# Order of the last two units, places of the weight chunks and one turn in a hybrid block kernel on eight cores

## What was changed

In the last group C's unit is computed ahead of B's, with all its passes; B's passes are then ordered `h_lo`, `h_hi`, low part, each of the first two telling with `hlo_spent` that its tensor is spent. Buffers are taken into use at these points: `whi`'s first at C's high pass, the four of `h_lo` and `whi`'s second during B's passes, the four of `h_hi` at its end. `ORDER` and `UNITS`, the sums' banks and the lists of ACT and DVE follow. Apart from that, `x1_turn(0)` moves ahead of the last chunk of w_o. The diff, without the changes of `convolution` and `conv_c` to the numbers of the banks:

```diff
-RING, MORE, MID, HALF, FREED = 17, 4, 10, 4, 6
+RING, MORE, MID, HALF, FREED = 17, 4, 10, 6, 4
...
-        order += [i + 2, i + 7, i + 1, i + 3] + branches(g, 0) + [i, i + 4, i + 5, i + 6] + branches(g, 1)
+        order += [i + 2, i + 7, i + 1, i + 3] + branches(g, 0) + ([i, i + 4] if g < 7 else [i + 4, i]) + [i + 5, i + 6] + branches(g, 1)
...
-DONE_LAST = DONE[I_LAST - G_STEP + 4]
+DONE_LAST = DONE[I_LAST - G_STEP]
...
-UNITS += [I_GRP + G_STEP * g + n for g in range(GROUPS) for n in (2, 7, 0, 4)]
+UNITS += [I_GRP + G_STEP * g + n for g in range(GROUPS) for n in ((2, 7, 0, 4) if g < 7 else (2, 7, 4, 0))]
...
         if n == DONE_LAST - 2 + RING + MORE + MID:
-            queue = [RING + MORE + MID + m for m in range(HALF)] + queue
+            queue = [RING + MORE + MID] + queue
+        if n == DONE_LAST + RING + MORE + MID:
+            queue = [RING + MORE + MID + m for m in range(1, HALF)] + queue
         if n == DONE_LAST + RING + MORE + MID + HALF:
             queue = [RING + MORE + MID + HALF + m for m in range(FREED)] + queue
...
-        more_at += [h_at + 4 * D * n for n in range(4, 8)]
-        more_at += [split_at + 4 * D * n for n in (0, 1)] + [h_at + 4 * D * n for n in range(4)]
+        more_at += [split_at] + [h_at + 4 * D * n for n in range(4, 8)] + [split_at + 4 * D]
+        more_at += [h_at + 4 * D * n for n in range(4)]
...
                     elif place >= RING + MORE + MID:
-                        sp.wait_ge(hlo_spent, 1)
+                        sp.wait_ge(hlo_spent, 1 if place == RING + MORE + MID else 2 if place < RING + MORE + MID + HALF - 1 else 3)
...  (ACT)
-                conv(g, 2)
-                high(n + 2)
+                if g < 7:
+                    conv(g, 2)
+                    high(n + 2)
...
                 act.wait_ge(chunk_done, DONE[i + 4])
-                A(c_low[:, 0:EXT], acc(p + 3)[:, EXT:2 * EXT], ACT.Copy).then_inc(c_copied, 1)
-                conv_th(g, 2)
-                high(n + 3)
+                A(c_low[:, 0:EXT], acc(p + (3 if g < 7 else 2))[:, EXT:2 * EXT], ACT.Copy).then_inc(c_copied, 1)
+                if g < 7:
+                    conv_th(g, 2)
+                    high(n + 3)
                 act.wait_ge(c_summed, g + 1)
                 A(c_th[:], c_own[:], ACT.Tanh).then_inc(c_tanh, 1)
+                if g == 7:
+                    conv(7, 2)
+                    conv_th(7, 2)
...  (DVE)
+                if g == 7:
+                    conv_c(7)
+                    conv_c_silu(7)
                 conv(g, 2)
                 if g == 7:
                     x_scaled(7, 0)
...
-                conv_c(g)
+                if g < 7:
+                    conv_c(g)
...
                 silu(g, 2)
-                conv_c_silu(g)
+                if g < 7:
+                    conv_c_silu(g)
...  (PE)
-            def last_units(ib, pb, ic, pc):
-
-                free(pb)
-                number_b, b_hi, b_lo = parts(ib)
-                for k in range(KT):
-                    for n, part in enumerate((h_hi, h_lo)):
-                        T.matmul(acc(pb)[:], b_hi[:, k * P:(k + 1) * P], part[:, k, :], start=(k == 0 and n == 0), stop=False)
+            def last_units(ic, pc, ib, pb):
+
                 free(pc)
                 number_c, c_hi, c_lo = parts(ic)
+                pe.wait_ge(wlo_ready, number_c + 1)
                 for k in range(KT):
                     mm = T.matmul(acc(pc)[:, 0:2 * EXT].rearrange("p (a t) -> p a t", a=2), c_hi[:, k * P:(k + 1) * P], h_ext[:, :, k, :],
                                   start=(k == 0), stop=False)
                 mm.then_inc(hlo_spent, 1)
+                for k in range(KT):
+                    mm = T.matmul(acc(pc)[:, 0:EXT], c_lo[:, k * P:(k + 1) * P], h_ext[:, 0, k, :], start=False, stop=(k == KT - 1))
+                mm.then_inc(chunk_done, 1)
+                free(pb)
+                number_b, b_hi, b_lo = parts(ib)
                 pe.wait_ge(wlo_ready, number_b + 1)
+                for part in (h_lo, h_hi):
+                    for k in range(KT):
+                        mm = T.matmul(acc(pb)[:], b_hi[:, k * P:(k + 1) * P], part[:, k, :], start=(k == 0 and part is h_lo), stop=False)
+                    mm.then_inc(hlo_spent, 1)
                 for k in range(KT):
                     mm = T.matmul(acc(pb)[:], b_lo[:, k * P:(k + 1) * P], h_hi[:, k, :], start=False, stop=(k == KT - 1))
                 mm.then_inc(chunk_done, 1)
...
-                    last_units(i, p + 2, i + 4, p + 3)
+                    last_units(i + 4, p + 2, i, p + 3)
...
                         if b == 0 and kb == 0:
                             pe.wait_ge(mf_ready, half + 1)
+                        if half == 1 and b == 1 and kb == 1:
+                            x1_turn(0)
                         own_acc(I_WO + 4 * half + 2 * b + kb, P_WO + b, mf, 4 * half + 2 * kb, half == 0 and kb == 0, half == 1 and kb == 1)
...
-            x1_turn(0)
```

More of the change, by code:

```diff
@@ L483, in convolution @@
         def convolution(g, n):
-            return ((2 * g, 0, 2, P_GRP + 4 * g), (2 * g + 1, 1, 7, P_GRP + 4 * g + 1), (16 + g, 2, 0, P_GRP + 4 * g + 2))[n]
+            return ((2 * g, 0, 2, P_GRP + 4 * g), (2 * g + 1, 1, 7, P_GRP + 4 * g + 1), (16 + g, 2, 0, P_GRP + 4 * g + 2 + g // 7))[n]
         def group_heads(g):
@@ L1151, in conv_c @@
                 tile = 24 + g
-                p = P_GRP + 4 * g + 3
+                p = P_GRP + 4 * g + 3 - g // 7
                 dve.wait_ge(c_copied, g + 1)
@@ L1861, in _, with x1_turn @@
             ssm_chunks(15, 16)
+            def x1_turn(half):
+                pe.wait_ge(x1_ready, half + 1)
+                for j in range(2):
+                    mm = T.transpose(bank[2 + half][:, j * P:(j + 1) * P], x1[:, QTR * half + j * P:QTR * half + (j + 1) * P], ident)
+                mm.then_inc(x1_turned, 1)
             for half in range(2):
@@ L1870, in _ @@
                             mix_turn(1)
[L1872 to L1876, removed]
             def n_sum(n):
```

## The computation

```python
h = rms_norm(x, g_norm_mix)
proj = h @ w_in
z, xbc, dt_raw, q, kv, att_g, mix_g = jnp.split(proj, SPLIT_POINTS, axis=-1)
xbc = jax.nn.silu(causal_dwconv(xbc, conv_w, conv_b))
xs, bm, cm = jnp.split(xbc, [D_INNER, D_INNER + SSM_GROUPS * SSM_STATE], axis=-1)
y = ssd_chunked(xs, dt, a, bm, cm) + d_skip * xs        # 8 groups of 4 heads
y = rms_norm(y * jax.nn.silu(z), g_ssm_norm)            # by group
y_ssm = y @ w_ssm_branch
o_c, o_s, o_w = nsa_sweep(...)                          # three branches of attention
y_att = (gate[0] * o_c + gate[1] * o_s + gate[2] * o_w) @ w_attn_branch
mixed = g_ssm * y_ssm + g_att * y_att                   # gates: sigmoid of mix_g
x = x + mixed @ w_o
h = rms_norm(x, g_norm_mlp)
x = x + jnp.square(jax.nn.relu(h @ w_up)) @ w_down
return rms_norm(x, g_norm_final)
```

## Where the time went without the edit

| | us |
|---|---|
| median of 3 runs | 462.23 (461.32 to 463.01) |
| the profiled execution | 463.68 |
| its span, slowest core (core 1) | 461.6 |
| spans of cores 0 to 7 | 454.2, 461.6, 454.9, 458.3, 454.3, 458.6, 455.7, 458.4 |
| PE busy on core 1 | 450.0 (97%) |
| PE weight loads | 338.8 (73%) |
| DVE busy | 247.6 (54%) |
| ACT busy | 175.7 (38%) |
| read from HBM by core 1 | 102.67 MB |

### Profiler output for the unedited kernel

The page is one execution under the profiler, slowest core; times in us unless marked ns, Lnnn a source line. Parts: engine busy times, 40 slices in busy tenths (PEclk is TensorE's granted clock), DMA queues, the critical chain, the costliest instruction groups (busy, mean ns, idle before and its releaser), DMA issues.

```text
span 461.6 us, 7491 instructions; the slowest of 8 cores (454.2 to 461.6 us)
## 1 busy us (share of the span) xinstructions
PE 450.0 (97%) x3016; PEld 338.8 (73%) x3016; DVE 247.6 (54%) x477; ACT 175.7 (38%) x314; POOL 10.5 (2%) x25
## 2 busy tenths in 40 slices
PE   8999999999999999999999999999999999999985
PEld 8877777888877877777787778777877755566642
DVE  0678773653477769568667665476566531110000
ACT  4744631554545436444444434343335120000001
POOL 0320000000000000000000000000000000000000
PEclk9999999999999999999999999999999999999996
DMA  7999836543865145144335499996885799999991
GB/s 209 283 329 340 284 102 225 197 168 140 250 203 183 47 138 182 48 165 154 108 126 177 122 297 332 339 320 206 256 272 157 263 312 342 333 327 305 352 339 30
DMA packets 30273, 103.41 MB, mean 224 GB/s; under 512 B 3408, under 2 KB 5232, under 8 KB 30240
## 3 DMA queue, kind: packets, MB, share of 16 engines
q1 hardware_dynamic: 28352, 101.45, 67.5%
q0 software_dynamic: 384, 0.78, 0.9%
q10 hardware_dynamic: 1504, 0.72, 0.6%
HBM read 102.67 MB, written 0.26 MB: 223 GB/s over the span
## 4 chain that ended last, share of the span: by engine, by line
PE 89%; DMA 7%; DVE 2%; SPq 1%; ACT 1%; issue 1%; DVEq 0%
PE bank L1467 23%; PE bank L1414 22%; PE bank L1417 11%; DMA raw<-in_weights 7%; PE bank L1491 7%; PE bank L1496 3%; PE bank L1624 2%; PE bank L1695 2%; PE bank L1644 2%; PE bank L1507 2%; PE bank L1667 2%; PE bank L1683 2%; PE bank L1631 2%; PE bank L1429 1%; PE bank L1425 1%; PE bank L1402 1%
## 5 line engine op out<-in xcount | busy, mean ns | idle before, releaser
L1414 PE MATMUL bank<-h_both,whi 128*128 128x512 f32 x432 | 106.1, 398 | 0.0
L1414 PEld LDWEIGHTS bank<-h_both,whi 128*128 128x128 f32 x432 | 79.1, 188 | 20.1 <-issue 3.2
L1136 DVE SCALAR_TENSOR_TENSOR grp<-bank,vec,grp 128x511 f32<-128x511 f32 (+2 forms) x72 | 53.9, 748 | 49.3 <-ACT grp L729 47.6
L900 DVE TENSOR_TENSOR raw_low<-raw,whi 128x1024 fp32r<-128x1024 f32 x53 | 64.4, 1219 | 27.6 <-ACT whi L600 27.5
L600 ACT ACTIVATE whi<-raw 128x1024 fp32r<-128x1024 f32 x53 | 55.7, 1054 | 29.7 <-PE bank L1496 26.9
L1417 PE MATMUL bank<-h_both,raw_low 128*128 128x512 f32 x216 | 53.6, 390 | 0.0
L1417 PEld LDWEIGHTS bank<-h_both,raw_low 128*128 128x128 f32 x216 | 40.6, 188 | 8.6
L729 ACT ACTIVATE grp<-bank,vec 128x512 f32<-128x512 f32 x24 | 18.7, 778 | 62.3 <-issue 39.7
L1467 PE MATMUL bank<-raw,h_own 128*64 128x256 f32 x320 | 39.8, 387 | 0.0
L1467 PE MATMUL bank<-raw,uf 128*64 128x256 f32 x256 | 31.5, 405 | 2.1 <-DMA raw<-in_weights 2.1
L1491 PE MATMUL bank<-whi,h_both 128*128 128x512 f32 x128 | 31.8, 401 | 0.0
(11 more groups left out here) (269 smaller groups left out, 537.7 us busy)
## 6 DMA issues: line engine op xcount, KB each, us to landing
raw<-in_weights SPq DMA_DIRECT2D x188, 512.0 KB, 10.5
x_all<-in_x SPq DMA_DIRECT2D x4, 512.0 KB, 7.9
raw<-in_weights SPq DMA_DIRECT2D x2, 256.0 KB, 18.5
cst<-in_consts POOLq DMA_DIRECT2D x1, 278.0 KB, 8.1
mask<-in_consts POOLq DMA_DIRECT2D x1, 256.0 KB, 9.2
g_final<-in_g_final ACTq DMA_DIRECT2D x2, 128.0 KB, 10.9
x_own<-in_x ACTq DMA_DIRECT2D x2, 128.0 KB, 9.2
w<-in_w POOLq DMA_DIRECT2D x1, 192.0 KB, 10.5
```

The costliest lines, as they stand in the source:

```text
L900: V.tensor_tensor(w_lo[:], arrival(UNITS[n])[0][:], w_hi[:].bitcast(F32), ALU.subtract).then_inc(wlo_ready, 1)
L1136: ins = V.scalar_tensor_tensor(grp[:, j, back:S], acc(p)[:, 0:S - back], vec[:, tap:tap + 1], grp[:, j, back:S], ALU.mult, ALU.add)
L1414: T.matmul(acc(p)[:], w_hi[:, k * P:(k + 1) * P], part[:, k, :], start=(k == 0 and n == 0), stop=False)
```

## On the chip

Faster: a run takes 0.52% less time than it did.

| | us |
|---|---|
| before, median of 20 runs | 462.27 |
| changed, median of 20 runs | 459.90 |
| ratio, 95% interval | 0.9948 (0.9936 to 0.996) |
| profiled execution, changed | 459.01 |
| spans of cores 0 to 7, changed | 454.6, 455.9, 457.1, 454.1, 454.5, 456.2, 456.6, 454.4 |

The change makes the kernel 0.5% faster, 2.4 us by the medians; 458.4 was predicted, with 457.0 to 461.2 around it. (The ratio leaves out executions in which a whole die was disturbed.)

The account below looks back on a forecast made before the run. Core 1's last weights bound the kernel: 463.68 - 2.2 (landing) - 2.7 (clock) = 458.8 for the profiled execution. The median was put at 458.4, own range 457.0 to 459.8, stated range to 461.2.

Parts of the forecast that it names:

- What bounds the kernel: End of core 1, the slowest: arrival of the last weight chunks, with a wait and half clock behind it.
- The weights still end it: Core 1 after the change: weights allow 451.2 us at the last square, TensorE without waits 449.7.
- The hole and its filling: Core 1's nearly idle DMA at 360 to 362 us is filled because buffers come free sooner.
- The landing: Last weight chunks on core 1 arrive 2.2 us sooner, the middle of bounds 1.5 and 2.9.
- Core 0's 387 GB/s: Core 0's rate in 360 to 364 us, read as one core moving alone; used for the landing's lower bound.
- From 384 us on: Core 1's DMA windows are full from there, at 341 GB/s, the rate used to price the hole.
- On a core such as core 0 ... that is the whole gain: Cores not waiting for weights gain only TensorE's 1.05 us, which moves no slowest core.
- the second rival: DMA in 354 to 376 us: memory gives no more, weights land at most 0.5 us sooner, median 461.7; chance 0.12.
- 1 to 1.5 us: Wait for weights left on core 1 after the change, at granted clock 1.00 to the end.
- TensorE's 1.05 us: Idle removed on every core: 0.55 us before the cb matmuls, 0.50 before the first hf matmuls.
- The clock's 2.7 us: Core 1's last matmuls ran at half clock behind the weight wait; keeping full clock saves about 2.7 us.
- the first rival: End of a core: the remaining weight wait still halves the clock, so only 2.2 us is won, median 460.0; chance 0.14.

Follow-up runs that it names:

- late places: Changed kernel, its first SyncE issue on the new places held until the middle of B's h_hi pass: 461.23 us, 0.9992 of the kernel before.
- the places alone: Kernel before with B's h_lo pass first, then C's high pass, freeing h_lo's four places 1.9 us sooner: 0.9966, then 0.9977 in a second measurement.
- second profile of the changed kernel: Changed kernel measured again without any edit: 457.86 us, 0.9949 of the kernel before.
- the three sets: The three groups of follow-up measurements, each beside the kernel before on the same chip; its medians there: 461.11, 460.29 and 460.23 us.
- the kernel before with the own chunks first: Kernel before with the last group's own chunks i+1 and i+3 ahead of unit i+7, in loads and TensorE's list: 460.26 us, 0.9999.

## Afterwards

### Why the prediction was right, and where its size was off

**What bounds the kernel: right for the kernel before.** Order and turn with late places give 0.9992, the turn alone 0.9993, the places alone 0.9977; a hole 2.7 us longer costs 3.2. For the changed kernel "The weights still end it" holds in the first profile (core 2 waits 1.4 us) and not in the second, where the slowest cores wait for none.

**The hole and its filling: right.** The issue came at 355.54 (355.7 predicted), and the share in 360 to 362 went from 0.06 to 0.96.

**The landing, 2.2 us: about right.** On core 1 the last wait for weights ended 449.99 - 354.75 = 95.2 us after the start of the two units, and ends 447.08 - 354.40 = 92.7 after it now; on the core that is now the slowest, 448.38 - 354.96 (its C unit's start) = 93.4. Core 1 was the latest of the cores before, though: over all cores that wait ahead of this same chunk, the wait ended 94.2 to 95.2 us after that start before (four cores) and ends 92.6 to 93.4 after it now (seven), 1.8 us by the means. Two readings behind the 2.2 were wrong. Core 0's 387 GB/s "while core 1 stood", or "alone", is 360 in 360 to 362, when core 1 stood, and 414 in 362 to 364, when core 1 moved 303; and the rate of the full queue is not 341 "From 384 us on" but 311 in 408 to 428.

```profile
360.00:362.00 2.00, 2.00 (x19) 1.14 (x18) 1.66 (x3) 0.45 (x2) 0.00 (x0) 1.00 0.95 360
362.00:364.00 2.00, 2.00 (x19) 1.41 (x19) 1.73 (x4) 0.63 (x1) 0.00 (x0) 1.00 1.05 414
```

**"On a core such as core 0 ... that is the whole gain": wrong in the profile of the result.** Core 0 went from 454.2 to 454.6 us and now waits 0.6 us for weights. Its rate in 360 to 364 fell from 387 to 299 GB/s. That the early core paid for the late one, as the second rival has it, fits this but isn't shown. In the second profile of the changed kernel core 0 waits for none, and the whole gain is there: 448.90 - 17.25 = 431.65 us from TensorE's first unit to the last sums, where it needed 449.37 - 16.39 = 432.98. The wait of "1 to 1.5 us" on core 1 was 0.9 in the first profile and nothing in the second.

**TensorE's 1.05 us: slightly too small.** 34.11 to 32.85 is 1.26 us on core 1: 0.67 up to the cb matmuls (13.06 to 12.39 us after the start of the units; 0.55 predicted) and the rest, 0.59, on the way to hf (0.50 predicted). Alone none of it showed in the time. With the places early no core waits, and then it counts: 0.9977 for the places against 0.9948 for all is 1.3 us, what the table of TensorE's times gives (433.0 to 431.7). The two ratios come from different chips, and no run has the new order of B and C with the places of the early run.

**The clock's 2.7 us: the term that was mis-sized.** "463.68 - 2.2 - 2.7 = 458.8" comes close to the profiled execution of the changed kernel (459.01). But 462.23 - 2.2 - 458.4 = 1.6 us of the term were carried into the median. Without it the median comes to 462.23 - 2.2 = 460.0, and 459.90 was measured: just outside the forecast's own range, 457.0 to 459.8, and the number of the first rival. The stated range held because it took that rival in, and not because its mechanism came: in the profile the clock is 1.00 on every core to the end of its last weight chunk. That 2.2 alone meets the median so closely is partly luck, as the landing and TensorE share the gain differently in the two profiles.

The record has the mean clock of each core in other executions. In the 51 of the kernel before that count beside the three sets, that of the slowest core was below 0.995 in one (0.993, 463.2 us); in the execution I read it was 0.991. A price that one execution showed was taken for one that most executions pay. Its 1.45 us above the median was the sign; the prediction named it and took off 0.4 of it. Two limits remain: the twenty executions behind 462.27 have no clock on record, and a mean also counts the clock behind the last matmul, so it doesn't prove a drop. Nor is the price surely gone: the changed kernel's longest counted execution (462.02 us) has 0.993 on its slowest core, and one with the places alone has 0.991 (463.54 us).

**The first rival's condition was wrong too.** It took the length of the wait for what drops the clock. In the kernel before with the own chunks first, core 0 waits as long as core 1 did in the earlier trace rows, and the clock stays at 1.00 behind it; one window:

```profile
448.36 1.08 PE L1467 MATMUL bank<-raw,uf 128*64 128x256 f32 x8 [1.85 <-DMA raw<-in_weights]
449.63 1.08 PE L1467 MATMUL bank<-raw,uf 128*64 128x256 f32 x8 [0.19 <-DMA raw<-in_weights]
```

```profile
450.00:451.00 1.00, 1.00 (x12) 0.53 (x8) 0.00 (x0) 0.00 (x0) 0.00 (x0) 1.00 0.09 35
```

So a wait of 1.9 us can drop the clock and need not. What decides between the two isn't settled here.

### What to carry to other kernels

Where a long stretch ends on its weight stream, look for the last moment at which the stream stood idle, and for the buffer whose release ended that idle time; in this kernel that release set the end, and filling a hole before it gained nothing. Work saved on the compute engine behind it counts only once the stream is ahead; then the slowest core is the one that began last. And a price seen in one profiled execution, such as a dropped clock, goes into a forecast of the median only as often as other executions pay it.

### What the runs showed of the hardware

The rate of full DMA engines isn't one number. At a share of 0.99 to 1.00 core 1 moved 293 GB/s in 364 to 376, 341 in 384 to 408 and 311 in 408 to 428 before, and 330, 324 and 339 in the changed kernel. The other seven cores show the same: in 384 to 408 they went from 339 to 343 down to 310 to 327, in 408 to 428 from 312 to 316 up to 334 to 342. The slow stretches lie elsewhere when the hole is gone; what makes them isn't known, and no run here was made for it. For 2 us core 0 reached 414 GB/s while core 1, by its own times, moved 303. Whether a core gets more because its neighbour idles isn't shown.

A core's lateness can be settled early. In each profile the cores without a wait for weights need the same time from TensorE's first unit to the last sums within 0.2 us, while that first unit begins up to 3.3 us apart (16.13 to 19.43 us with h_lo's places early, again).
